# Halo units with one row tile each, own row tiles and halo keys transposed by DMA, and another order of the first loads

### Which function is being tuned?

```python
h = _rmsnorm(x, norm_g[i])
proj = h @ w_in[i]
qa, ka, va, za, qg, kg, vg, glr, zg, gate_a, gate_b = jnp.split(proj, split_idx, axis=-1)
att = _dilated_attention(qa, ka, va, pos, ...)             # branch A
y_a = (att * jax.nn.silu(za)) @ w_att_proj[i]
# branch B: gated linear attention, 4 heads, keys of 128, values of 256
logit = (glr @ w_g2 + b_g)
lg = (jax.nn.log_sigmoid(logit) / GLA_TAU)
#   per chunk: o = (q*exp(cum)) @ state + intra-chunk part
#              state = exp(last)*state + (k*exp(last-cum))^T @ v
lin = _gla(...)
y_b = (lin * jax.nn.silu(zg)) @ w_gla_proj[i]
y = jax.nn.sigmoid(gate_a) * y_a + jax.nn.sigmoid(gate_b) * y_b
x = x + y @ w_out[i]
x = x + (p[i] @ w_ple[i]) * sigmoid(_rmsnorm(x) * g_ple @ w_ple_gate[i])
```

### Which lines change?

Each halo unit gets one row tile (three steps at the start hold four, two and two); the tiles 27 to 31 fall into the first five steps of the chunk loop. The own tiles 16 to 31 are transposed by DMA from the normalised tile straight into `hTo`, and the decayed keys of the halo units by DMA straight into `kd4`; TensorE's transposes and VectorE's copies of both go. The weight of the keys comes in four loads by head in place of four by rows, and a head's unit waits for its own. The first loads are x tile 0, the identity alone, the norm gain, x tiles 1 and 2, the small gate constants and x tile 3; the masks come later. VectorE normalises the first tiles before it splits the gate weight.

```diff
-X_STEPS = ([[0, 1, 2, 3]] + [[4, 5], [6, 7]] + [[t] for t in range(8, 18)] + [[18, 19], [20, 21], [22, 23], [24, 25]]
-           + [[26, 27], [28, 29], [30, 31], [], []])
+X_STEPS = [[0, 1, 2, 3], [4, 5], [6, 7]] + [[t] for t in range(8, 32)] + [[] for _ in range(12)]
...
+    def x_columns(t):
+        sp.wait_ge(s["xn"], t + 1)
+        if t >= 18:
+            sp.wait_ge(s["hT_in%d" % (t % 2)], 16 * ((t - 16) // 2))
+        sp.dma_start_transpose(out=m.hT_of(t), in_=m.xn_of(t)).then_inc(s["hT_in%d" % (t % 2)], 16)
+
+    def key_rows(u):
         h = u % 4
         sp.wait_ge(s["ktT"], u + 1)
...
-        sp.dma_start_transpose(out=m.ktk4[(u // 4) % 2][:, :, h, :], in_=m.ktT[unit_tile(u)]).then_inc(s["kd_in%d" % h], 16)
+        dst = m.kd4[u // 4][:, :, h * 128:(h + 1) * 128] if u < 16 else m.ktk4[(u // 4) % 2][:, :, h, :]
+        sp.dma_start_transpose(out=dst, in_=m.ktT[unit_tile(u)]).then_inc(s["kd_in%d" % h], 16)
+
+    def x_next(t):
+        if t >= 16:
+            x_columns(t)
+        for n in range(32):
+            if X_BEFORE[n] == t:
+                x_load(n)
+
+    x_load(0)
+    sp.dma_start(out=m.ident, in_=m.cbf_d[:, 0:128]).then_inc(s["cbf_in"], 16)
+    sp.dma_start(out=m.ngb, in_=m.ng_d).then_inc(s["ngb_in"], 16)
+    x_load(1)
+    x_load(2)
+    for dst, src in ((m.w2rep, m.w2_d), (m.parts, m.parts_d), (m.gbT, m.gb_d)):
+        sp.dma_start(out=dst, in_=src).then_inc(s["w2_in"], 16)
+    x_load(3)
+    sp.wait_ge(s["wk_in0"], 16)
+    for t in range(4):
+        x_next(t)
...
+    for u in range(32):
+        key_rows(u)
+        for t in X_STEPS[2 + u]:
+            x_next(t)
...
@@ TensorE
-        if u == 0:
-            pe.wait_ge(s["wk_in0"], 32)
-            pe.wait_ge(s["wk_in1"], 32)
+        if u < 4:
+            pe.wait_ge(s["wk_in%d" % u], 16)
...
-        if u >= 1:
-            k_transposes(u - 1)
         for t in X_STEPS[1 + u]:
-            x_transposes(t)
+            if t < 16:
+                x_transposes(t)
...
@@ ScalarE and VectorE, in the chunk loop (normalise(t) on VectorE)
+        for t in X_STEPS[22 + j]:
+            stats(t)
...
@@ VectorE
-        if u >= 1:
-            key_rows(u - 1)
         for t in X_STEPS[1 + u]:
-            rows(t)
+            if t < 16:
+                rows(t)
...
-    for k in range(4):
-        pool.dma_start(out=m.Wkg[:, 2 * k:2 * k + 2, :], in_=columns(m, 2 * k, 2 * k + 2, C_KG, 512)).then_inc(
-            s["wk_in%d" % (k // 2)], 16)
+    for h in range(4):
+        pool.dma_start(out=m.Wkg[:, :, h * 128:(h + 1) * 128], in_=columns(m, 0, 8, C_KG + h * 128, 128)).then_inc(
+            s["wk_in%d" % h], 16)
```

More of the change, by code:

```diff
@@ L108, with x_slot @@
 X_ORDER = [j for b in (3, 2, 1, 0) for j in range(4 * b, 4 * b + 4)] + list(range(16, 32))
-X_STEPS = ([[0, 1, 2, 3]] + [[4, 5], [6, 7]] + [[t] for t in range(8, 18)] + [[18, 19], [20, 21], [22, 23], [24, 25]]
-           + [[26, 27], [28, 29], [30, 31], [], []])
-def x_bank(t):
-    return 6 + t % 2 if t < 26 else 2
+X_STEPS = [[0, 1, 2, 3], [4, 5], [6, 7]] + [[t] for t in range(8, 32)] + [[] for _ in range(12)]
+def x_slot(t):
+    return t % 4 if t < 27 else t % 3
+X_BEFORE = [max([p for p in range(t) if x_slot(p) == x_slot(t)], default=None) for t in range(32)]
+X_USES = [sum(1 for p in range(t + 1) if x_slot(p) == x_slot(t)) for t in range(32)]
 class Memory:
@@ L280, in xn_of @@
     def xn_of(self, t):
-        return self.xg[X_ORDER[t]] if t < 16 else self.xn[t % 2]
+        if t < 16:
+            return self.xg[X_ORDER[t]]
+        return self.xn[t % 2] if t < 26 else self.xg[12 + t % 4]
     def hT_of(self, t):
@@ L336 @@
 SIGNALS = (
-    "cbf_in", "ngb_in", "w2_in", "const_b", "pos_in", "x_in0", "x_in1", "x_in2", "x_in3", "wgl_in", "wk_in0", "wk_in1", "wq_in", "wv_in", "w1_in", "w2_in0", "w2_in1", "w2_in2",
-    "x_sq", "x_ln", "x_rs", "xn", "x_tr", "hT",
+    "cbf_in", "mask_in", "ngb_in", "w2_in", "const_b", "pos_in", "x_in0", "x_in1", "x_in2", "x_in3", "wgl_in", "wk_in0", "wk_in1", "wk_in2", "wk_in3", "wq_in", "wv_in", "w1_in", "w2_in0", "w2_in1", "w2_in2",
+    "x_sq", "x_ln", "x_rs", "xn", "x_tr", "hT", "hT_in0", "hT_in1",
     "posf", "ang", "angstep", "angle", "table",
@@ L348 @@
     "u_st0", "u_st1", "u_in", "g_zero", "w2part", "negb", "wglr", "glr_ps", "glr", "glrd", "glrb", "glrc", "lgt_ps", "ef",
-    "sp", "cum", "nr", "ek", "eq", "dec", "k_ps", "q_ps", "ktT", "qtT", "kt_ps", "ktk", "kd_in0", "kd_in1", "kd_in2", "kd_in3", "gt_ps", "gt", "s_ps", "u0", "sb0",
+    "sp", "cum", "nr", "ek", "eq", "dec", "k_ps", "q_ps", "ktT", "qtT", "kd_in0", "kd_in1", "kd_in2", "kd_in3", "gt_ps", "gt", "s_ps", "u0", "sb0",
     "U", "Sb", "v_ps", "vg", "att_ps", "am", "kv_ps", "o_ps", "osq", "oln", "ors", "ubb",
@@ L372, in x_load @@
         j = X_ORDER[t]
[L373 to L392, removed]
+        if X_BEFORE[t] is not None:
+            sp.wait_ge(s["xn"], X_BEFORE[t] + 1)
+        sp.dma_start(out=m.xt[x_slot(t)], in_=m.xs[j * 128:(j + 1) * 128, :]).then_inc(s["x_in%d" % x_slot(t)], 16)
+    def x_columns(t):
[4 more added lines that the diff above has]
+    def key_rows(u):
         h = u % 4
         sp.wait_ge(s["ktT"], u + 1)
-        if u >= 20:
-            sp.wait_ge(s["kd_in%d" % h], 16 * ((u - 16) // 4))
+        if u >= 4:
+            sp.wait_ge(s["kd_in%d" % h], 16 * (u // 4))
         if u == 20:
@@ L400, in sp_gla @@
             sp.wait_ge(s["kv_ps"], 8 * ((u - 24) // 4) + 8)
-        sp.dma_start_transpose(out=m.ktk4[(u // 4) % 2][:, :, h, :], in_=m.ktT[unit_tile(u)]).then_inc(s["kd_in%d" % h], 16)
+        dst = m.kd4[u // 4][:, :, h * 128:(h + 1) * 128] if u < 16 else m.ktk4[(u // 4) % 2][:, :, h, :]
[17 more added lines that the diff above has]
+        x_next(t)
+    for dst, src in ((m.trif, m.trif_d), (m.gqb, m.gq_d), (m.gkb, m.gk_d), (m.gqk, m.gqk_d), (m.gnb, m.gn_d)):
+        sp.dma_start(out=dst, in_=src).then_inc(s["const_b"], 16)
+    sp.dma_start(out=m.cbf[:, 128:13 * 128], in_=m.cbf_d[:, 128:13 * 128]).then_inc(s["mask_in"], 16)
+    for t in X_STEPS[1]:
+        x_next(t)
+    for u in range(32):
+        key_rows(u)
+        for t in X_STEPS[2 + u]:
+            x_next(t)
     sp.wait_ge(s["k_ps"], 32)
@@ L468, in hT_wait @@
 def hT_wait(eng, s, n):
-    eng.wait_ge(s["hT"], n)
+    eng.wait_ge(s["hT"], min(n, 16))
+    if n > 16:
+        eng.wait_ge(s["hT_in0"], 16 * ((n - 15) // 2))
+        eng.wait_ge(s["hT_in1"], 16 * ((n - 16) // 2))
 def attn_project(nc, m, s, b, tile, col, done):
@@ L567, in pe_attention @@
         if i == 3:
+            pe.wait_ge(s["mask_in"], 16)
             pe.wait_ge(s["v_one"], 7)
@@ L620, in x_transposes @@
         pe.wait_ge(s["xn"], t + 1)
-        if t >= 26:
-            pe.wait_ge(s["hT"], t)
-        elif t >= 2:
+        if t >= 2:
             pe.wait_ge(s["hT"], t - 1)
-        pv = m.bankb[x_bank(t)].rearrange("p (c t) -> p c t", t=128)
+        pv = m.bankb[6 + t % 2].rearrange("p (c t) -> p c t", t=128)
         for c in range(8):
@@ L679, in q_proj @@
         mm.then_inc(s["q_ps"], 1)
[L681 to L689, removed]
     def halo_rows(c):
         if c == 0:
-            pe.wait_ge(s["ktk"], 16)
-            pe.wait_ge(s["hT"], 26)
+            for h in range(4):
+                pe.wait_ge(s["kd_in%d" % h], 64)
+            pe.wait_ge(s["hT"], 16)
         if c >= 2:
@@ L743, in state_sum @@
             for h in range(4):
-                pe.wait_ge(s["kd_in%d" % h], 16 * (n + 1))
+                pe.wait_ge(s["kd_in%d" % h], 16 * (n + 5))
         for hp in range(2):
@@ L798, in pe_gla @@
             k_proj(u)
-            k_transposes(15)
             q_proj(u)
         halo_rows(2 * x)
-        if X_STEPS[17 + x]:
-            pe.wait_ge(s["ktk"], 16)
-            x_transposes(X_STEPS[17 + x][0])
         if x >= 1:
@@ L808, in pe_gla @@
         halo_rows(2 * x + 1)
-        if X_STEPS[17 + x]:
-            x_transposes(X_STEPS[17 + x][1])
         if x >= 1:
@@ L1023, in stats @@
         col = m.ss1[:, t:t + 1]
[L1024 to L1027, removed]
+        act.wait_ge(s["x_in%d" % x_slot(t)], 16 * X_USES[t])
+        if 18 <= t < 26:
+            act.wait_ge(s["hT_in%d" % (t % 2)], 16 * ((t - 16) // 2))
+        if t >= 30:
+            act.wait_ge(s["hT_in%d" % (t % 2)], 16 * ((t - 18) // 2))
+        act.activation(out=m.xn_of(t), in_=m.xt[x_slot(t)], func=AF.Square, accum_out=col).then_inc(s["x_sq"], 1)
         act.wait_ge(s["x_sq"], t + 1)
@@ L1423, in normalise @@
         v.wait_ge(s["x_rs"], t + 1)
-        v.scalar_tensor_tensor(out=m.xn_of(t), in0=m.xt[t % 4], scalar=m.ss1[:, t:t + 1], in1=m.ngb, op0=ALU.mult,
+        v.scalar_tensor_tensor(out=m.xn_of(t), in0=m.xt[x_slot(t)], scalar=m.ss1[:, t:t + 1], in1=m.ngb, op0=ALU.mult,
                                op1=ALU.mult).then_inc(s["xn"], 1)
@@ L1428, in rows @@
         v.wait_ge(s["x_tr"], t + 1)
-        v.tensor_copy(out=m.hT_of(t), in_=m.bankb[x_bank(t)].rearrange("p (c t) -> p c t", t=128)).then_inc(s["hT"], 1)
```

(22 more changed lines are left out.)

### What did one profiled run look like?

One profiled execution on the slowest core, in us unless ns is written; L12 is line 12 of the kernel. 1 busy time (PEld: TensorE's weight loads), 2 busy tenths in 40 slices (PEclk: granted clock), 3 DMA queues, 4 the chain that ended last, 5 costly groups with the idle time before them and its releaser, 6 DMA issues.

```text
span 1228.0 us, 24113 instructions; the slowest of 8 cores (1220.4 to 1228.0 us)
## 1 busy us (share of the span) xinstructions
PE 1134.5 (92%) x7136; PEld 588.1 (48%) x7136; DVE 727.9 (59%) x1436; ACT 591.1 (48%) x1371; POOL 78.7 (6%) x121
## 2 busy tenths in 40 slices
PE   2677898889889999999999999979999999999998
PEld 1333444444446666655555555544444444444443
DVE  4889645666776666666666667644433333337765
ACT  2667437667755555555655555543331112223422
POOL 1000001100010000000000000030001311000011
PEclk9889899999999999999999999999999999999999
DMA  8665205421133100022202753290035685009733
GB/s 204 154 147 162 78 9 82 80 44 34 41 56 62 32 10 15 15 44 54 49 19 36 126 100 75 62 100 1 1 103 65 72 103 66 1 18 223 151 124 120
DMA packets 114094, 90.28 MB, mean 74 GB/s; under 512 B 76848, under 2 KB 101680, under 8 KB 113968
## 3 DMA queue, kind: packets, MB, share of 16 engines
q0 software_dynamic: 53472, 42.51, 21.6%
q1 hardware_dynamic: 60496, 46.23, 15.2%
HBM read 91.30 MB, written 16.84 MB: 88 GB/s over the span
## 4 chain that ended last, share of the span: by engine, by line
PE 75%; DVE 10%; ACT 7%; issue 6%; DMA 1%; DVEq 1%; ACTq 0%; SPq 0%; POOL 0%; POOLq 0%
PE bank L480 24%; PE bank L892 9%; PE bank L851 7%; PE bank L928 5%; PE bank L887 4%; PE bank L909 4%; PE bank L531 2%; PE bank L699 2%; PE bank L885 2%; PE bank L498 2%; PE bank L663 2%; PE bank L524 2%; PE bank L525 2%; ACT ubb L1109 2%; DVE ubb L1502 1%
## 5 line engine op out<-in xcount | busy, mean ns | idle before, releaser
L480 PE MATMUL bank<-wbuf,hTo 128*128 128x512 bf16 x1152 | 265.8, 380 | 2.6 <-DVE kqn L1294 2.6
L480 PEld LDWEIGHTS bank<-wbuf,hTo 128*128 128x128 bf16 x1152 | 129.4, 119 | 97.3 <-issue 3.6
L1017 ACT ACTIVATE PT<-bank 128x512 bf16<-128x512 f32 x192 | 104.2, 595 | 42.2 <-PE bank L533 41.6
L892 PE MATMUL bank<-hTo,wfc 128*128 128x512 bf16 x512 | 121.0, 379 | 0.0
L1280 DVE TENSOR_REDUCE ssq<-sqs 128x8 f32<-128x512 f32 x117 | 79.9, 683 | 59.4 <-ACT sqs L1006 53.9
L1179 ACT ACTIVATE sg<-bank 128x512 f32<-128x512 f32 x64 | 38.2, 598 | 151.9 <-PE bank L892 151.9
L851 PE MATMUL bank<-hTo,wbuf 128*128 128x512 bf16 x384 | 83.5, 379 | 1.1 <-DVE uaT L1360 0.9
L480 PE MATMUL bank<-wbuf,hTh 128*128 128x512 bf16 x336 | 82.0, 388 | 2.3 <-DVE kqn L1294 2.3
L892 PEld LDWEIGHTS bank<-hTo,wfc 128*128 128x128 bf16 x512 | 50.1, 98 | 60.4
L1293 DVE TENSOR_TENSOR tr<-bank,rs 128x128 f32<-128x128 f32 x117 | 34.1, 292 | 70.3 <-ACT rs L966 62.1
L1609 DVE TENSOR_TENSOR sg<-bank,sg 128x512 f32<-128x512 f32 x32 | 22.1, 692 | 85.3 <-ACT sg L1179 85.3
(11 more groups left out here) (215 smaller groups left out, 2018.0 us busy)
## 6 DMA issues: line engine op xcount, KB each, us to landing
wbuf<-w_in POOLq DMA_DIRECT2D x26, 512.0 KB, 5.6
xt<-xs SPq DMA_DIRECT2D x16, 512.0 KB, 4.7
xr<-xs SPq DMA_DIRECT2D x16, 512.0 KB, 3.9
out<-of POOLq DMA_DIRECT2D x16, 512.0 KB, 2.9
scr<-ost SPq DMA_DIRECT2D x32, 130.0 KB, 1.9
nat<-scr SPq DMA_DIRECT2D x32, 130.0 KB, 2.7
ubst<-xs SPq DMA_DIRECT2D x8, 512.0 KB, 3.5
U<-xs SPq DMA_DIRECT2D x8, 512.0 KB, 5.1
```

The costliest lines, as they stand in the source:

```text
L480: mm = pe.matmul(m.banks[tile % 3], lhsT=m.hsrc(b.L0, 128, b.d, c), rhs=W[:, c, :], start=(c == 0), stop=(c == 7))
L892: mm = pe.matmul(B[2 * p + 1], lhsT=wt[:, goff + c, :], rhs=m.hTo[:, c, tok], start=(c == 0), stop=(c == 7))
L1017: act.activation(out=m.PT[e % 4], in_=m.banks[4 + which], func=AF.Exp, scale=0.125).then_inc(s["ex"], 1)
```

### What were the times without the change?

| | |
|---|---|
| median of 3 runs | 1230.59 us (1228.41 to 1412.82) |
| profiled execution, time | 1229.57 us |
| its span, slowest core | 1228.0 us (cores 1220.4 to 1228.0) |
| TensorE busy | 1134.5 us, 92% |
| VectorE busy | 727.9 us, 59% |
| ScalarE busy | 591.1 us, 48% |
| chain that ended last | TensorE 75%, VectorE 10%, ScalarE 7%, issue 6%, DMA 1% |

### Did it help?

New time over old: 0.9973, so close to no change.

The changed kernel takes 1225.96 us (median of 11 runs) where the kernel before takes 1229.10 us in the runs beside it: 3.1 us less, ratio 0.9973, 95% interval 0.9963 to 0.9983. The medians are over all runs; the ratios leave out those in which the cores of one die ran at a lower granted clock and took longer. The profiled execution took 1226.21 us, its slowest core spans 1224.4 us.

A forecast was written before the change was run, and what follows sets the result against it. The prediction took nearly full VectorE to set the pace of the halo units. Gains of 12 (units), 4 (start) and 4 (halo sums), less 5 (chunk loop), made 15 us: 1215 us, range 1200 to 1229.

The forecast's parts named there:

- 12 in the halo units: Halo units, first key product to unit 16's: 12 us counted as gained of 18.5 us of work removed from nearly full VectorE.
- 4 at the start: Before the halo units: loading the norm gain earlier and splitting the key weight give some 4 us.
- 4 in the halo sums: Halo sums, taken as bound by TensorE: losing six tile transposes gains 4 us.
- less 5 in the chunk loop: Chunk loop: five tiles moved in cost ScalarE and VectorE about 1 us each between chained steps, 5 us back.
- The way to the other side: Units and chunk loop: saturated queues, late tiles, units at 5.7 us or half a microsecond longer; near 1238 us; no separate chance.

### Why was the prediction wrong?

The forecast was 15 us gained (1215 us), as 12 in the halo units, 4 at the start and 4 in the halo sums, less 5 in the chunk loop. Measured are 3.1 us. By the stages of the profiled executions the sum was 12.4 us too high: 5.6 in the halo sums and the wait ahead of them, 3.7 in the chunk loop, 1.7 at the start, 1.4 in the units.

**Main cause that so little was left: the chunk loop took back 8.7 of some 12.5 us gained before it.** Five chunks took 63.0 us in place of 54.4. With the tile's statistics alone moved into ScalarE's 1.48 us wait for VectorE's scan (the running sum of the gate), they took 54.7 us and the kernel 1219.74 us in place of 1225.96; with nothing but those statistics added to the kernel before, five chunks took 63.1 us and the kernel 1238.95 us. So ScalarE's order in the loop is the cause, shown both ways. The forecast had the mechanism, time between chained steps, but priced it at 1 us a tile, which no row shows, and laid it to ScalarE and VectorE; it is 1.73 us, almost the full 1.77 us that ScalarE is held, and ScalarE's alone. The page's busy time hid this: ScalarE's records fill only some 7.4 to 7.6 us of every 10 in the loop before, yet its waits in a chunk of 10.4 us sum to 1.9 us, and none lies where the statistics were put. The Trainium skill, "PSUM — Partial Sum Buffer", section "Engine vs sequencer instructions", says that ScalarE's queue is strictly first in, first out; the trace agrees, since the output norms start at 204.11 us, right after the statistics.

**Halo units: near in size, the reason in part.** Forecast 12 us, measured 10.6 (89.8 to 79.2 us; 9.2 against another execution of the same units). The reason given was that VectorE, nearly full, would lose 18.5 us of work. On core 5 it lost 16.2 us in the units (83.6 to 67.4). It was busy 30.4 of 31.4 us in the last five unit steps before, and 18.1 of 23.2 after: 8.2 us gained. In the first eleven it was busy 53.2 of 60.3 us, and they gained 2.6 us. The gain came where VectorE was full, where two tiles became one and where the own tiles' copies left it; no run separates these. With the keys turned on TensorE again, and so 6.7 us of copies back on VectorE, the units were 1.7 to 3.1 us longer. With two tiles per unit again, and two buffers for them, the units took 95.9 us in spite of the transfers. The queues did fill, to 1.07, as forecast.

**Halo sums: the term that missed by most.** Forecast 4 us gained for six tile transposes fewer, 0.67 us each, which no row shows; measured 0 (the median of 8 cores), and 1.6 us more of waiting ahead of them. The transposes are worth 1.7 us: with the keys turned on TensorE again, and these transposes still gone, the sums took 45.5 us against 47.2. In the changed kernel that went to TensorE's clock. Each core had waited 3.5 to 4.2 us for the last key; the first 32 products then took 6.9 to 9.8 us to the start of the next one (median 8.6), against 6.9 at the full clock, and on each core the sums exceeded 45.5 us by that loss, to within 0.1 us. What the forecast left out is that the last key now reaches the sums by a loaded queue: on core 5 it was written at 114.41 us, issued at 115.81 us, behind a tile's transfer and a load, and landed 4.46 us later. The Trainium skill, "VectorE: DVE Perf Modes", section "The three transpose paths", gives a 128x128 transpose 390 ns on TensorE and 1309 ns by DMA. The traces agree in kind: four such blocks took TensorE 0.38 us and VectorE's copy 0.42 us, against those 4.46 us.

**Start: near or too high, not settled.** Forecast 4 us, measured 2.3; against another execution of the same start as before, 4.8. The reason was misread: the first normalisation at 18.84 us was said to wait for the norm gain. On that core the gain had landed at 15.1 us, and VectorE stood before the gate weight; on five of the other cores the gain did come last, at 13.8 to 15.2 us. The slowest core of the kernel before:

```profile
18.50 0.43 DVE L1508 COPY Wglr<-Wgl 128x1024 bf16<-128x1024 bf16 x1 [8.71 <-DMA Wgl<-w_in]
```

The change moved both out of the way, and on core 5 the first normalisation starts at 8.64 us. But the second waits for its tile until 13.99 us, the fifth tile's load is issued at 20.30 us and lands 11.02 us later, and the first unit's key product comes at 35.5 instead of 37.9 us (medians). No run changed this part alone.

**The way to the other side** (saturated queues, units no shorter) didn't come: the queues filled, and on core 5 two waits of 3.4 and 3.9 us were all that TensorE directly paid for transfers in and right behind the units.

### What carries over to other kernels?

In a loop, each pass follows the last through a ring of steps on several engines, each waiting for the one before. Work moved into the loop costs what it adds to the engine that closes this ring, at the point where it stands in that engine's order: look for the waits of that engine in one pass, and put the work into one of them. The same 1.77 us of ScalarE cost 1.73 us per chunk behind the scaled states, where it had no wait, and under 0.1 us in front of the decays, where it waits for the scan. A transposing transfer frees TensorE and VectorE, but its latency shows where a stage waits for the last one: TensorE waited 3.94 us for the last key, against 1.64 us with the keys turned on TensorE. In the middle of the units no wait of TensorE for a key's transfer shows.

### What did the runs show of the hardware?

The first halo sums after the wait for the last key, TensorE's timeline of the changed kernel in groups of four products: core 5, then the first rows of cores 1 and 3.

```profile
120.50 1.02 PE L721 MATMUL bank<-ktk,wbuf 128*128 128x512 bf16 x4 [3.94 <-DMA ktk<-wbuf]
121.36 1.62 PE L721 MATMUL bank<-vg,wbuf 128*128 128x512 bf16 x4
122.78 1.91 PE L721 MATMUL bank<-ubb,wbuf 128*128 128x512 bf16 x4
124.48 1.32 PE L721 MATMUL bank<-late,xg 128*128 128x512 bf16 x4
125.64 1.03 PE L721 MATMUL bank<-ktk,wbuf 128*128 128x512 bf16 x4
```

```profile
117.69 1.87 PE L721 MATMUL bank<-ktk,wbuf 128*128 128x512 bf16 x4 [3.82 <-DMA ktk<-wbuf]
```

```profile
116.50 1.02 PE L721 MATMUL bank<-ktk,wbuf 128*128 128x512 bf16 x4 [3.88 <-DMA ktk<-wbuf]
```

On core 5 the engine starts at full speed after 3.94 us of waiting, falls to the lower of its two levels (1.2 of 2.4 GHz) some 1 us into the work, and is back at 125.64 us: the wait is paid for after it ends. That is one case of three. Of 8 cores with waits of 3.5 to 4.2 us, two did this, five (as core 1) had the lower level from the first product on, and one (core 3, after 3.88 us) never fell. With a wait of 1.64 or 1.65 us before the same products, in the run with the keys turned on TensorE, none of the 8 cores fell.

The queues' load goes with a transposing transfer's latency: keys landed 2.5 us after issue (median) in the kernel before, where they go by transfer only from unit 16 on, and 6.2 to 7.0 us (medians by destination, first 12 units, core 5) among the loads of the halo units.
